# The casts of the weights to bf16 moved from GpSimd to ScalarE in a two-layer hybrid decoder trunk

### What does this kernel compute?

```python
for l in range(DEPTH):                                  # 2 layers, D_MODEL 1024, SEQ 2048
    h = rmsnorm(x, norm_g[l])
    proj = jnp.einsum('bsd,de->bse', h, w_in[l])        # 9992 columns, split into 16 parts
    ...
    o_sb = stick_breaking_attention(sb_q, sb_k, sb_v) * silu(sb_z)      # 8 heads of 64
    o_dn = rmsnorm(gated_delta_rule(cq, ck, cv, g, beta)) * silu(dn_z)  # 4 heads of 128
    o_rt = head_groupnorm(retention_chunkwise(rq, rk, rt_v)) * silu(rt_z)
    o_mem = memory_cross_attention(mem_q, mem, mem_norm_g[l], w_mem_kv[l])
    gates = sigmoid(gate_logits + b_gate[l])            # 4 gates of 1024 channels
    merged = (gates[:, :, 0] * (o_sb @ w_br_sb[l]) + gates[:, :, 1] * (o_dn @ w_br_dn[l])
              + gates[:, :, 2] * (o_rt @ w_br_ret[l]) + gates[:, :, 3] * (o_mem @ w_br_mem[l]))
    x = x + merged @ w_out[l]
return rmsnorm(x, final_norm_g)
```

### What does the change do?

The functions `w` and `wo`, with their waits, leave the program of GpSimd and stand in the program of ScalarE, at the same places of the common order. The instruction is an activation with the function Copy in place of a tensor copy. Semaphores, slots, staging buffers and the planner are the same; the planner gives the casts no cost on any engine. The swapped copies for the rotary embedding (`wswap`) stay on GpSimd.

```diff
@@ in gpsimd_program
-            def w(u):
-                w = u["w"]
-                i = w["load"]
-                free_slot(w)
-                r, n = w["rows"], w["n"]
-                pool.wait_ge(SE(f"w_ld{i % 2}"), 16 * (i // 2 + 1))
-                pool.tensor_copy(out=wbp[w["slot"]][:, 0:r, 0:n], in_=wst[i % 2][:, 0:r, 0:n]).then_inc(SE("w_cast"), 1)
...
-            def wo(u):
-                i = u["i"]
-                pool.wait_ge(SE(f"w_ld{i % 2}"), 16 * (i // 2 + 1))
-                pool.tensor_copy(out=wout[:, u["ec"], :, :], in_=wst[i % 2][:, :, :]).then_inc(SE("w_cast"), 1)
...
@@ in scalar_program
+            def free_slot(w):
+                if w["old"]:
+                    after(act, w["old"]["done"])
+
+            def w(u):
+                w = u["w"]
+                i = w["load"]
+                free_slot(w)
+                r, n = w["rows"], w["n"]
+                act.wait_ge(SE(f"w_ld{i % 2}"), 16 * (i // 2 + 1))
+                act.activation(out=wbp[w["slot"]][:, 0:r, 0:n], in_=wst[i % 2][:, 0:r, 0:n], func=AF.Copy).then_inc(SE("w_cast"), 1)
+
+            def wo(u):
+                i = u["i"]
+                act.wait_ge(SE(f"w_ld{i % 2}"), 16 * (i // 2 + 1))
+                act.activation(out=wout[:, u["ec"], :, :], in_=wst[i % 2][:, :, :], func=AF.Copy).then_inc(SE("w_cast"), 1)
```

More of the change, by code:

```diff
@@ L1593, in barrier @@
                 bar(pool, "pool", u)
-            part = dict(w=w, wo=wo, wswap=wswap, d_head=d_head, d_hist=d_hist, d_ksq=d_ksq, c_qg=c_qg, c_gb2=c_gb2, s_Sd=s_Sd, s_n3=s_n3, g_add=g_add, b_diff=b_diff,
+            part = dict(wswap=wswap, d_head=d_head, d_hist=d_hist, d_ksq=d_ksq, c_qg=c_qg, c_gb2=c_gb2, s_Sd=s_Sd, s_n3=s_n3, g_add=g_add, b_diff=b_diff,
                         rt_qk=rt_qk, rt_qc=rt_qc, m_pn=m_pn, bar=barrier)
@@ L1850, in barrier @@
                 bar(act, "act", u)
-            part = dict(norm=norm, fnorm=norm, dn_gates=dn_gates, d_z=d_z, d_cp=d_cp, d_silu=d_silu,
+            part = dict(w=w, wo=wo, norm=norm, fnorm=norm, dn_gates=dn_gates, d_z=d_z, d_cp=d_cp, d_silu=d_silu,
                         d_lk=d_lk, c_rk=c_rk, c_qsq=c_qsq, c_eg=c_eg, c_dd=c_dd, c_ptm=c_ptm, c_ev=c_ev, c_uo=c_uo, s_n1=s_n1, s_n3=s_n3, m_sq=m_sq,
```

### What does the profiler show before the change?

One profiled execution on the slowest core, in us unless ns is written; L12 is line 12 of the kernel. 1 busy time (PEld: TensorE's weight loads), 2 busy tenths in 40 slices (PEclk: granted clock), 3 DMA queues, 4 the chain that ended last, 5 costly groups with the idle time before them and its releaser, 6 DMA issues.

```text
span 3745.3 us, 66634 instructions; the slowest of 8 cores (3716.1 to 3745.3 us)
## 1 busy us (share of the span) xinstructions
PE 2886.3 (77%) x20104; PEld 1377.0 (37%) x20104; DVE 2449.7 (65%) x3466; ACT 1596.2 (43%) x2694; POOL 1587.3 (42%) x1512
## 2 busy tenths in 40 slices
PE   4666776999978888886667667589898888887944
PEld 1333443554434343332233344345443334333411
DVE  3876556454799899951377766464548898999212
ACT  3655333486334444421265644337733344433211
POOL 1444332422464747753033433333235556667500
PEclk9877767999989898888887777599999899878977
DMA  5323102212110101013442310221120101100233
GB/s 155 100 77 85 35 24 79 58 29 66 34 32 22 34 17 30 18 43 91 135 136 74 102 46 24 56 66 41 49 59 17 30 26 32 32 15 9 60 112 112
DMA packets 347208, 211.78 MB, mean 57 GB/s; under 512 B 9984, under 2 KB 325888, under 8 KB 346880
## 3 DMA queue, kind: packets, MB, share of 16 engines
q1 hardware_dynamic: 346880, 207.52, 20.4%
HBM read 190.72 MB, written 16.78 MB: 55 GB/s over the span
## 4 chain that ended last, share of the span: by engine, by line
PE 39%; issue 20%; DVE 16%; POOL 13%; DMA 7%; ACT 4%; DVEq 1%; SPq 0%; POOLq 0%; ACTq 0%; PEldq 0%
PE ps L2294 9%; POOL s_bw L1589 6%; PE ps L2528 5%; POOL s_mT L1561 4%; PE ps L2547 3%; DVE s_dacc L1915 3%; PE ps L2594 3%; DVE s_bP L2120 2%; DMA s_xt<-xT 2%; PE ps L2573 2%; PE ps L2538 2%; PE ps L2558 2%; PE ps L2585 2%; DMA s_wst<-w_in 2%; POOL s_wb L1487 2%
## 5 line engine op out<-in xcount | busy, mean ns | idle before, releaser
L2120 DVE TENSOR_TENSOR_SCAN s_bP<-s_br,s_bP,s_zerob 128x512 f32<-128x512 f32 (+3 forms) x640 | 881.7, 1382 | 75.5 <-ACT s_br L1804 30.2
L1589 POOL TENSOR_TENSOR s_bw<-s_bP 128x512 bf16<-128x512 f32 (+3 forms) x464 | 543.0, 1177 | 416.1 <-DVE s_bP L2120 337.7
L2294 PE MATMUL ps<-s_hT,s_wb 128*128 128x512 bf16 x2176 | 594.2, 426 | 70.6 <-POOL s_wb L1487 50.0
L1487 POOL CAST s_wb<-s_wst 128x1024 bf16<-128x1024 f32 (+3 forms) x326 | 344.1, 1065 | 587.7 <-DMA s_wst<-w_in 308.3
L1804 ACT ACTIVATE s_br<-ps 128x512 f32<-128x512 f32 (+3 forms) x640 | 336.7, 532 | 490.7 <-DVE s_bP L2120 388.9
L2528 PE MATMUL ps<-s_hT,s_wb 128*128 128x512 bf16 x2048 | 519.6, 400 | 4.2 <-DVEq L1400 2.5
L2294 PEld LDWEIGHTS ps<-s_hT,s_wb 128*128 128x128 bf16 x2176 | 218.9, 107 | 359.2 <-issue 188.3
L1561 POOL TENSOR_TENSOR s_mT<-s_mT,s_mtmp 128x512 bf16<-128x512 bf16 x192 | 306.0, 1595 | 87.5 <-DVE s_mtmp L2092 87.5
L2573 PE MATMUL ps<-s_k_ident,s_bw 128*128 128x128 bf16 x2304 | 213.1, 243 | 135.2 <-POOL s_bw L1589 100.2
L2558 PE MATMUL ps<-s_sbk,s_sbq 64*128 64x512 bf16 (+3 forms) x640 | 242.7, 381 | 77.6 <-ACT s_br L1804 76.8
L1771 ACT ACTIVATE s_sg<-ps,s_bgate 128x512 f32<-128x512 f32 x256 | 175.5, 686 | 296.9 <-PE ps L2528 296.1
(11 more groups left out here) (258 smaller groups left out, 4641.1 us busy)
## 6 DMA issues: line engine op xcount, KB each, us to landing
s_wst<-w_in SPq DMA_DIRECT2D x252, 512.0 KB, 4.1
s_xt<-xT SPq DMA_DIRECT2D x8, 2048.0 KB, 13.6
s_wst<-w_out SPq DMA_DIRECT2D x16, 512.0 KB, 4.6
x_mid<-s_xt SPq DMA_DIRECT2D x4, 2048.0 KB, 9.6
s_xt<-x_mid SPq DMA_DIRECT2D x4, 2048.0 KB, 13.2
outT<-s_xt SPq DMA_DIRECT2D x4, 2048.0 KB, 8.2
s_wst<-w_mem_kv SPq DMA_DIRECT2D x8, 512.0 KB, 5.1
s_wst<-w_br_dn SPq DMA_DIRECT2D x16, 256.0 KB, 4.0
```

The costliest lines, as they stand in the source:

```text
L1487: pool.tensor_copy(out=wbp[w["slot"]][:, 0:r, 0:n], in_=wst[i % 2][:, 0:r, 0:n]).then_inc(SE("w_cast"), 1)
L1589: pool.tensor_tensor(out=wq[u["wi"]][pc["qb"]][:, 0:pc["n"]], in0=x[:, a + 1:b + 1], in1=x[:, a:b], op=ALU.subtract)._wait_ge(*S_(pc["S"]) ...
L2120: dve.tensor_tensor_scan(out=x[:, a:b][:, ::-1], data0=rr[u["rs"]][:, 0:pc["n"]][:, ::-1], data1=zerob[:, 0:1].broadcast_to([128, pc["n"]] ...
L2294: i = pe.matmul(ps[u["p"]["b"]][:, :], lhsT=wb(u["w"])[:, k, :], rhs=hT[:, k, tsl(u)], start=(k == 0), stop=(k == 7))
```

### How fast was the old version?

| | |
|---|---|
| time before, median of 3 runs | 3735.3 us (3731.14 to 3749.88) |
| profiled execution: time, span of its slowest core | 3746.7 us, 3745.3 us |
| TensorE matmul busy | 2886.3 us, 77% |
| VectorE (DVE) busy | 2449.7 us, 65% |
| ScalarE (ACT) busy | 1596.2 us, 43% |
| GpSimd (POOL) busy | 1587.3 us, 42% |
| mean granted TensorE clock of the cores | 0.844 to 0.849 |
| chain that ended last | PE 39%, issue 20%, DVE 16%, POOL 13%, DMA 7%, ACT 4% |

### Faster or slower?

The kernel now needs 1.2% more time.

The kernel became slower: the ratio of the time after to the time before is 1.0122, with a 95% interval of 1.0072 to 1.0172. The profiled execution of the changed kernel took 3778.9 us, its slowest core 3777.4 us. The median of the changed kernel is 3786.9 us, beside 3742.6 us of the kernel before over the same comparison. The forecast was 3725 us, with a range of 3665 to 3800 us: the time lies inside the range, but it moved the other way.

What follows compares the result with a forecast made beforehand. No engine alone was taken to bound the stages: short dependences limit DeltaNet, TensorE and VectorE the middle stage, GpSimd close behind. Gains of 40 us less 30 of delayed evacuations left about 10 us: 3725 us, range 3665 to 3800.

Steps and rivals of the forecast that it cites:

- The casts delay evacuations in the retention stage by 3 us a layer: Retention stage: casts on ScalarE delay its evacuations, 3 us a layer, part of 30 us of loss in all.
- The DeltaNet stage costs 5 us a layer net: DeltaNet stage: ScalarE's casts delay evacuations, 5 us a layer lost net of the stage's VectorE gain.
- The middle stage (stick-breaking attention with two merges) and its tail gain 20 us and lose 7, a net of 13 us a layer: Middle stage and tail: gain 15 us on the path plus 5 for GpSimd's own time; delayed evacuations cost 7.
- Most of the gain, 15 us: Middle stage and tail: VectorE time back at some 50 casts a layer puts 15 us on the path.
- The collision itself, up to 1 us of VectorE's time back per cast: Where VectorE works in SBUF: taps took 3.67 us beside two GpSimd casts, 2.3 undisturbed; up to 1 us back per cast.
- The strongest other side: DeltaNet and retention: half of some 200 casts delay the chain by 1.02 us, adding 100 us; 3795 us; slower 0.33.
- The cost of the cast: On ScalarE: a copy of 1024 columns takes 1.02 us.
- The estimate of 335 us of extra ScalarE time: Whole kernel: ScalarE gains about 335 us from the moved casts and goes from 43% to 52% busy.
- That no cast becomes shorter: All moved casts: none becomes shorter, and each keeps its waits, now in front of ScalarE's evacuations.

### Why was the prediction wrong?

**The main cause.** The kernel became 1.2% slower since the casts of the retention stage (retention, memory attention and the first merge) stand in ScalarE's order: that stage grew by 36.3 us in the first layer and 28.3 us in the second, 64.6 us in all, while everything else together fell by 23 us. With those casts alone put back on GpSimd the stage came back from 384 to 348 us and from 382 to 357 us on the cores compared. With all casts left on GpSimd, and ScalarE made to wait as they do and to copy scratch data at their places, the stage grew by 36.8 and 31.4 us. Neither half does it: the waits alone cost 27 us in both layers, the copies alone 22 us, both 68 us. The forecast, 10 us faster, had 6 us of loss for this stage in both layers; the 58.6 us between that and the measured 64.6 are more than the whole distance from a gain of 10 to the loss of 42 us that the stages add up to.

**How it comes about.** In this stage TensorE is busy for 307 of 345 us, and ScalarE empties many of its banks (the places where its results stand) and computes the softmax and the norms. A cast in ScalarE's order holds up all that stands behind it, by its own time and by its wait for a load or a slot, and TensorE then waits for those results: for results of ScalarE other than casts it waited 0.7 and 4.7 us in the two layers before the change and 18.4 and 18.0 us after it. Its waits for the casts themselves rose by 4.5 and 0.2 us alone. With ScalarE made only to wait, TensorE's waits for such results came to 6.7 and 11.8 us, with the scratch copies alone to 11.1 and 10.2, with both to 17.4 and 17.7.

The most striking bunch of casts has only a small part in this. In it five casts stood behind the last cosine, only two loads fit into the staging buffers, and ScalarE waited 4.5 and 3.9 us for loads, 13 us in all before it could empty a bank again. But TensorE's waits for casts came to 13.2 us there, and to 10.3 us at the same place before the change, and the kernel with waits and scratch copies loses as much over the stage without these two waits for loads.

The stage's loss comes in two parts. On one core of the kernel with waits and scratch copies, where the stage took 43 us longer than before, TensorE's time without a matmul rose from 38 to 63 us; the other 18 us are its matmuls themselves, 324.6 in place of 306.8 us, at a granted clock of 0.90 in place of 0.95. The clock was 1.00 from 750 to 870 us before the change, with TensorE busy for 93 to 97% of the time; in the same part of the stage after it was 0.91, 0.87 and 0.89, with TensorE busy for 91, 88 and 81%.

**Step by step.**

- *The casts delay evacuations in the retention stage by 3 us a layer.* This is the step that failed: it cost 32 us a layer in the mean. The price was small and had no row of that stage behind it. The busy table of that stage showed it: TensorE at 89% of the stage and at 93 to 97% for 120 us of it, with ScalarE busy for 79 to 92% of those 120 us. ScalarE's mean of 43% over the kernel, and of 57% over the stage, hide that.
- *The DeltaNet stage costs 5 us a layer net.* It cost 2.3 and 1.8 us, although ScalarE's busy time there rose from 262 us (in 518) to 322 us (in 521). The taps on VectorE became shorter, from 938 to 787 ns in the mean of the first layer, 21.5 us less of busy time; that the stage stood still since the two cancel is argued, not shown.
- *The middle stage (stick-breaking attention with two merges) and its tail gain 20 us and lose 7, a net of 13 us a layer.* The stage and the last merge fell by 12.5 us in each layer. The size was right, but in good part by luck (for some 50 casts taken there were 57). Most of the gain, 15 us, was to come from VectorE relieved of collisions with GpSimd, the scan above all. The scan of 512 columns took 1553 ns before and 1559 ns after, and all scans of that stage 437 and 433 us. The freed GpSimd time (421 us busy in that stage before, 372 after) is the likelier source, but no run here separates it.
- *The collision itself, up to 1 us of VectorE's time back per cast.* While two casts ran on GpSimd, three taps took 3.67 us where undisturbed ones take 2.3 us: 0.7 us a cast, and not 1. Without casts on GpSimd the taps fell from 938 to 787 ns in the mean, 21.5 us for the 66 casts of the stage, which is 0.3 us a cast. The Trainium skill ("SBUF — State Buffer", section "Who interferes with whom") says that a VectorE operation with two inputs in SBUF and a GpSimd operation that reads SBUF exclude each other, and that the second one to issue waits for the whole of the first. The direction of the taps agrees with it. In the middle stage it was GpSimd's casts that took long, 1388 ns in the mean beside 1052 in the retention stage, while the scan kept its time when they left. That the casts rather than the scan did the waiting there, or that enough other work of GpSimd was left to run beside the scan, is argued, not shown.
- *The strongest other side: half of the 200 casts of DeltaNet and retention delay the chain by a copy each, 3795 us.* It came within 10 us of the measured 3787 us, by luck and not by that mechanism: DeltaNet's casts, two thirds of them, cost 4 us, and in the retention stage copies alone cost 22 us of the 65.
- *The cost of the cast.* 1.02 us was taken for a block and 1.05 us measured. The estimate of 335 us of extra ScalarE time was too high: the casts into the six slots together took 306 us and those of the output projection's weights 17 us, and ScalarE's busy time rose by 288 us. That no cast becomes shorter was right for the retention stage alone (1052 and 1053 ns); over the kernel a block went from 1163 to 1051 ns.

What stays open: why the clock falls as far as it does in the retention stage, why the stage loses more with waits and copies together than the sum of both alone, and where the middle stage's 10 to 12 us a layer come from.

### What carries over to other kernels?

Before an operation moves to another engine, take the busy table of every stage in pieces of some 40 us, and look at the engine that gets it where the bounding engine is over 90% busy; an average over the kernel or even the stage hides a full stretch. Then look at what the bounding engine waits for, before and after: here not the moved casts but the other results of the engine that got them. An operation that waits (for a load, for a slot) costs its wait as well as its time on an engine that works in order, and the two can cost more together than the sum of each alone (68 us beside 49 here). Where stages differ, such a choice is made stage by stage: with the casts of the retention stage put back on GpSimd the loss of 1.2% was gone, and the middle stage kept its gain; that this is faster than leaving all casts on GpSimd was not shown (ratio 0.9976, 0.9922 to 1.0029).

### What did the runs show of the hardware that was not expected?

- In the retention stage a cast of a block of 128x1024 from float32 to bf16 takes as long on ScalarE (1053 ns) as on GpSimd (1052 ns). In the middle stage, beside a busy VectorE, it took 1388 ns on GpSimd.
- The mean of an operation that runs beside GpSimd can stay the same when GpSimd has 49 us less of work: 1553 and 1559 ns for the scan of 512 columns, while the scan of 256 columns went from 986 to 893 ns and the taps in another stage fell from 938 to 787 ns.
- The granted clock of the retention stage fell from 0.95 to 0.90 without a change in TensorE's work, when the work stood further apart; matmuls that took 307 us took 325, so that 18 us of the loss are of this kind beside 25 us of gaps.
